# The last rows of a mixture of experts, read back from memory: who weights and adds them

**Profile.** One profiled execution on the slowest core, in us unless ns is written; L12 is line 12 of the kernel. 1 busy time (PEld: TensorE's weight loads), 2 busy tenths in 40 slices (PEclk: granted clock), 3 DMA queues, 4 the chain that ended last, 5 costly groups with the idle time before them and its releaser, 6 DMA issues.

```text
span 1321.6 us, 14888 instructions
## 1 busy us (share of the span) xinstructions
PE 1169.0 (88%) x5692; PEld 676.8 (51%) x5692; DVE 509.0 (39%) x1015; ACT 377.0 (29%) x811; POOL 263.0 (20%) x302
## 2 busy tenths in 40 slices
PE   6999888899989978887999998889998999778896
PEld 5888555555333323324778874565552333223374
DVE  6335545533521111118552454473353111111373
ACT  5235545501111111105332454463011111110342
POOL 4003420110111111105320233201002111110261
PEclk8999998999999999889999998999999999899998
DMA  8610004140999999986142100044049999999922
GB/s 256 217 68 1 0 1 176 56 168 23 406 373 420 419 422 420 420 353 256 64 132 84 68 1 1 0 176 191 32 169 390 398 419 419 422 420 419 369 87 80
DMA packets 74752, 290.64 MB, mean 220 GB/s; under 512 B 21065, under 2 KB 22089, under 8 KB 50880
## 3 DMA queue, kind: packets, MB, share of 16 engines
q1 hardware_dynamic: 64896, 269.88, 51.3%
q0 software_dynamic: 8640, 15.71, 3.1%
q10 hardware_dynamic: 1152, 4.19, 0.8%
HBM read 275.11 MB, written 30.41 MB: 231 GB/s over the span
## 4 chain that ended last, share of the span: by engine, by line
PE 65%; DMA 14%; DVE 9%; ACT 6%; SPq 4%; issue 2%; POOL 1%; DVEq 0%; ACTq 0%; POOLq 0%
PE bank L2010 12%; DMA low<-in_w_up 9%; PE bank L1920 8%; PE bank L1748 7%; PE bank L2027 5%; PE bank L1724 5%; PE bank L2111 4%; PE bank L1761 3%; PE bank L1712 3%; DMA high<-in_w_up 3%; PE bank L1772 3%; PE bank L1842 2%; PE bank L1990 2%; PE bank L1834 2%; ACT high L999 2%
## 5 line engine op out<-in xcount | busy, mean ns | idle before, releaser
L1489 DVE TENSOR_TENSOR high<-high,bank 128x256 f32<-128x256 f32 x32 | 19.4, 605 | 262.1 <-ACT high L1046 262.1
L1920 PE MATMUL bank<-low,high 128*128 128x512 f32 x256 | 113.2, 595 | 0.0
L2010 PE MATMUL bank<-low,high 128*64 128x512 f32 x384 | 94.3, 647 | 21.0 <-DMA low<-in_w_up 19.2
L2027 PE MATMUL bank<-low,high 128*64 128x512 f32 x352 | 83.8, 618 | 13.5 <-ACT high L1048 13.5
L688 POOL TENSOR_TENSOR low<-low 128x128 f32<-128x128 f32 (+3 forms) x64 | 65.6, 1045 | 137.0 <-DVE low L1307 137.0
L2010 PE MATMUL bank<-low 128*64 128x512 f32 x320 | 74.1, 617 | 12.3 <-DMA low<-in_w_up 12.3
L1046 ACT ACTIVATE high<-bank 128x256 f32<-128x256 f32 x32 | 12.3, 384 | 227.1 <-PE bank L2010 227.1
L1920 PEld LDWEIGHTS bank<-low,high 128*128 128x128 f32 x256 | 47.4, 190 | 53.9 <-issue 53.9
L715 POOL DMA_INDIRECT low<-x_rows,tok_i x30 | 31.1, 1037 | 217.5 <-PE bank L1981 181.6
L2010 PEld LDWEIGHTS bank<-low,high 128*64 128x64 f32 x384 | 31.6, 149 | 81.6 <-issue 78.3
L1496 DVE COPY high<-bank 128x512 f32<-128x512 f32 x32 | 22.1, 692 | 123.0 <-PE bank L2027 123.0
(11 more groups left out here) (288 smaller groups left out, 2341.5 us busy)
## 6 DMA issues: line engine op xcount, KB each, us to landing
low<-in_w_down SPq DMA_DIRECT2D x20, 2048.0 KB, 28.3
low<-in_w_gate SPq DMA_DIRECT2D x18, 2048.0 KB, 26.4
low<-in_w_up SPq DMA_DIRECT2D x18, 2048.0 KB, 31.4
high<-in_w_gate SPq DMA_DIRECT2D x10, 2048.0 KB, 22.6
high<-in_w_up SPq DMA_DIRECT2D x10, 2048.0 KB, 27.9
high<-in_w_down SPq DMA_DIRECT2D x10, 2048.0 KB, 28.2
low<-in_w_in SPq DMA_DIRECT2D x6, 2048.0 KB, 12.8
low<-in_w_out SPq DMA_DIRECT2D x2, 4096.0 KB, 13.4
```

What stands on the lines that cost most here:

```text
L1920: last = pe.matmul(ps(2 * (k % 2) + kind), oT[kind][:, m, t * P:(t + 1) * P], w_o[:, c, half * HALF:(half + 1) * HALF], start=(m == 0), st ...
L2010: last = pe.matmul(ps(2 + b, lo=SLOT * e, hi=SLOT * (e + 1)), xgT[b][:, c, SLOT * e:SLOT * (e + 1)], w_gu[2 * slot + e][:, :, c], start=(c ...
L2027: last = pe.matmul(ps(6 + half, lo=SLOT * e, hi=SLOT * (e + 1)), hidT[b][:, j, SLOT * e:SLOT * (e + 1)], w_dn[2 * slot + e][:, j, half * H ...
```

**Timings so far.**

| what | value |
| --- | --- |
| time, median of 3 | 1324.8 us (1324.53 to 1325.17) |
| profiled execution, its own time | 1323.49 us |
| its span | 1321.6 us |
| TensorE matmul busy | 1169.0 us (88%) |
| VectorE busy | 509.0 us (39%) |
| ScalarE busy | 377.0 us (29%) |
| GpSimd busy | 263.0 us (20%) |
| 599 to 642 us (end of first layer): TensorE, VectorE, GpSimd busy | 33.67, 34.88, 28.18 us of 43.00 |
| 1245 to 1309 us (end of last layer): TensorE, VectorE, GpSimd busy | 58.55, 39.78, 28.89 us of 64.00 |

**Task.**

```python
for e in range(N_EXPERTS):
    hid = jax.nn.silu(t @ w_gate[e]) * (t @ w_up[e])
    y = y + combine[:, e:e + 1] * (hid @ w_down[e]).astype(jnp.float32)
...
h = h + hier_moe(rmsnorm(h, g_moe[i]), ...)
gate = jax.nn.sigmoid((rmsnorm(h, g_ple[i]) @ w_pg[i]).astype(jnp.float32))
h = h + (gate * (p[i] @ w_pe[i]).astype(jnp.float32)).astype(h.dtype)
```

**Patch.** VectorE weights and adds all four tiles. GpSimd's two calls, its helper and the semaphore `h_back` go. On VectorE, tile 1 now stands straight behind the first half's remainders, ahead of all of the second half's; before, two of the second half's remainders stood ahead of the sum of tile 1. Tile 3 stands where VectorE waited for GpSimd.

```diff
-    h_back = Signal("h_back", 4)
...
-                def from_memory(k, t):
-
-                    buffer, value = BACK[t]
-                    pool.wait_ge(back_in[buffer].sem, back_in[buffer].at(L, value))
-                    alone(pool)
-                    for a in range(2):
-                        pool.tensor_scalar(back[t][:, a], back[t][:, a], back_w[:, a, t:t + 1], None, ALU.mult).then_inc(step.add(L), 1)
-                    step.wait(L)
-                    for a in range(2):
-                        pool.tensor_tensor(h[:, t], h[:, t], back[t][:, a], ALU.add).then_inc(h_back.sem, 1)
-                        pool.wait_ge(h_back.sem, h_back.at(L, 2 * k + a + 1))
-
...
-                from_memory(0, 1)
                 ple_root(0)
                 ple_root(1)
-                from_memory(1, 3)
                 ple_root(2)
                 ple_root(3)
...
                 ple_split(0)
                 for c in range(3, DC):
                     gate_low(0, c)
-                gate_low(1, 0)
-                gate_low(1, 1)
-                dve.wait_ge(h_back.sem, h_back.at(L, 2))
+                from_memory(1)
                 from_banks(1)
-                for c in range(2, DC):
+                for c in range(DC):
                     gate_low(1, c)
                 ple_split(1)
                 from_memory(2)
                 from_banks(2)
                 if L + 1 < DEPTH:
                     embed(0)
-                    dve.wait_ge(h_back.sem, h_back.at(L, 4))
+                    from_memory(3)
                     from_banks(3)
...
                 else:
                     embed(0)
-                    dve.wait_ge(h_back.sem, h_back.at(L, 4))
+                    from_memory(3)
                     from_banks(3)
```

**After the run.** The kernel now needs 0.99% less time.

The changed kernel takes 1309.45 us (median of 4 runs, 1307.73 to 1310.67), against 1324.66 us for the kernel before (median of 4 runs, 1320.68 to 1325.17). The ratio is 0.9901, with a 95% interval of 0.9876 to 0.9925: 13.1 us less, between 9.9 and 16.4. It is not the quotient of the two medians, which lie 15.2 us apart; this text counts by the ratio. The profiled execution took 1310.67 us, its span is 1308.9 us, against 1321.6 us before, 12.7 us less.

What follows compares the result with a forecast made beforehand. VectorE's queue order at the two layer ends was taken to decide when TensorE goes on. 1324.8 less 4.5 (first layer) and 2.6 (last layer) gives 1317.7 us, 8 in 10 between 1314.8 and 1320.6.

Steps and rivals of the forecast that it cites:

- The sum of tile 1: End of first and last layer: VectorE finishes this sum about 2.9 us earlier; TensorE resumes 2.8 and 2.6 us earlier.
- Tile 3 in the first layer: First layer's end: its sum starts some 5.3 us earlier, next layer's transposes follow; gain with tile 1 about 4.5 us.
- ScalarE's order: First layer's end: together with TensorE's products, 2.8 us earlier, it bounds the gain to about 4.5 us.
- the clock: Work behind TensorE's waits at both layer ends: no gain from a higher clock was counted.
- Tile 3 in the last layer: Last layer's end: nothing waits for tile 3, so no gain was counted.
- The way to the other side: Layer ends: VectorE, 5.2 us more work per layer, delays TensorE; gains lost plus some 2 us per layer: 1329; slower: 0.04.
- the same three steps: Tile 1's sum in the first layer, tile 3's there (together 4.5 us), tile 1's in the last layer (2.6 us).

**Why the prediction was right in direction and too small.**

**Direction and main cause: right.** The kernel ends 13.1 us earlier (9.9 to 16.4), where 7.1 us were forecast. The main cause is that GpSimd no longer adds 128x1024 rows while VectorE makes the remainders of the gate weights. Each of GpSimd's additions of tile 1 held up one remainder, which took 2.9 us instead of 0.74, and the sum of tile 1, for which TensorE waits, stood behind them. With two weightings and two additions put back on GpSimd, on a spare buffer that nobody waits for, the changed kernel lost 10.7 of its 13.1 us (give or take about 4, an estimate from the two intervals). The stage from the start of the gate product to the last pair's rows for tile 3, which wait for the sum of tile 1, took 10.36 us in both layers, instead of 7.08 and 7.19.

**The sum of tile 1.** Forecast: TensorE goes on 2.8 us earlier in the first layer and 2.6 us in the last. Measured: 2.96 and 2.85 us. The step held; it rested on undisturbed remainders of 0.68 us and 2.60 us for the tile's two rows, and both came out so. Three things make it up: about 4.3 us that the additions took from VectorE are gone, tile 1's rows cost 2.6 us, and two remainders of 0.68 us now stand behind the sum and no longer ahead of it. No run changed that order alone, so its 1.4 us are an estimate from the rows.

**Tile 3 in the first layer.** Forecast: the next layer's transposes come 4.5 us earlier in all, of which 2.8 were tile 1's; TensorE's own products and ScalarE's order were to hold the rest to 1.7 us, for which no row was given. Measured: 2.63 us on top of tile 1's 2.96. VectorE had waited 5.45 us for GpSimd, which needed 11.8 us to weight and add tile 3, where VectorE needs 2.60. The sum of tile 3 came 5.7 us earlier, counted from the first of the remainders behind which tile 1 stands (5.3 forecast), and of TensorE's wait of 3.04 us 0.41 us were left. So what bounded the gain was TensorE's own products; ScalarE's order could hold back 0.41 us at most. This term was 0.9 us too small.

**The step that failed: the clock, a term put at nothing.** The prediction took the work behind each wait at the length it had before. But before, TensorE ran that work in part at 1.2 GHz: the granted clock was 0.52 to 0.62 behind the 3.04 us wait for the transposes, and 0.50 behind the waits of 0.90 and 1.49 us ahead of the last layer's last rows. With the waits gone it was 1.00, and the two stages took 7.21 instead of 8.55 us and 2.51 instead of 4.30: 3.1 us in the stages that no term held. In the kernel before, with spare products put into these waits, the clock stayed at 1.00 and the stages shrank to 7.20 and 2.61 us, with the waits as long as ever; so the lower clock came from the idle time. That kernel as a whole was not faster (ratio 1.0014, 0.9996 to 1.0031), so these 3.1 us are shown for the stages and not for the total. The Trainium skill, page "TensorE: Matmul & The Clock Gate", section "What's actually happening", says that the clock is set by how busy TensorE has been recently; the run with spare products agrees.

**Tile 3 in the last layer.** Forecast: nothing there waits for it. That held for the kernel before only because TensorE came late. With tile 3 alone given back to GpSimd the last stretch took 40.82 us instead of 40.19. VectorE's taking it over kept 0.6 us that would else have been lost.

**The way to the other side.** VectorE, with 5.2 us more work ahead of the second half's remainders, was to become what TensorE waits for. Only tile 1's 2.6 us stand there; tile 3's stand behind them, where VectorE had waited 5.45 us. Ahead of tile 3's last rows TensorE did wait for VectorE, in the first layer, before and after: 0.45, 1.81 and 1.44 us before, 1.35 us in the changed kernel. So the waiting shrank, as the 4.3 us that the remainders had lost beside GpSimd were more than the 2.6 us taken over.

**What is left.** Forecast were 7.1 us; the same three steps measured 8.4, the clock added 3.1, and the untouched stages took 0.1 back: 11.4 us of the 12.7 us between the two profiled spans. The other 1.3 us lie outside the stages that the change touches; no run shows a cause for them, nor for the rest up to the ratio's 13.1. That the 604.8 us between the two layer ends agree to 0.1 us in these two profiles is in part luck: over the six profiles they differ by up to 2.0 us. Tile 1 alone given back cost 9.4 us and tile 3 alone 6.2 us by their ratios, 7.6 and 4.6 us by the stages; either pair sums to more than the gain counted the same way (13.1 and 11.4).

**What to carry to other kernels.**

Work given to GpSimd is not free because nobody waits for it: compare the longest of VectorE's instructions beside it with their median, as the shares of busy time hide the delay. When a change removes a wait of TensorE, read the granted clock behind that wait too; the products there may have run at half the clock, and the gain is then larger than the wait. And a wait that costs nothing now may do so as soon as another one is gone.

**What the runs showed of the hardware.**

- GpSimd's additions held VectorE up far more than its weightings. In the kernel before, each of the four additions of tile 1 left one remainder at 2.85 to 2.90 us instead of 0.74. While GpSimd weighted rows with a scalar per partition (5.86 us for two, from 602.09 us of the trace before), three remainders took 2.07 us as in the changed kernel. But beside the weightings of tile 3 one VectorE call that weights and adds a row took 2.02 us instead of 1.28, and the weighting beside it 3.98 us instead of 2.86. By the rule of the Trainium skill (page "SBUF — State Buffer", section "Who interferes with whom"), a VectorE instruction with two inputs in SBUF contends with a GpSimd instruction that reads SBUF, as weightings and additions both do. Here that holds for the additions and for that call, while the remainders beside weightings kept 0.74 us; the measurement decides.
- The lower clock did not follow every wait. Ahead of the first layer's gate product TensorE idled 2.01 us in the kernel before and ran on at 1.00. In the changed kernel with spare work on GpSimd it idled 2.09 us at the same place and ran on at 0.52. In that kernel one wait of 2.81 us stands ahead of the first layer's last rows, and the stage from there to the second gate step took 4.07 us, at a mean granted clock of 0.72 in the 6 us around it; in the kernel before three waits of 0.45, 1.81 and 1.44 us stand there, and it took 2.61 us at 1.00. So the length of a wait alone does not tell here whether the clock falls.
- VectorE weights and adds one row tile of 128x1024 in 1.28 us in one instruction; GpSimd needs 2.9 us for the weighting (up to 4.0 beside VectorE's work) and 2.4 to 2.8 us for the addition.
